# Output stage in order of weight units, conversion by halves, four more landing places, two result tiles, on eight cores

## The chip, the cores and the metric

The program runs on the 8 cores of one Trainium2 chip. Each core takes 136 of the 1088 tokens and reads all weights for itself; no core waits for another. The metric is device time in microseconds of the slowest core; the runs are given by their median.

## What is computed

One layer of a gated streaming encoder on 1088 tokens with 2048 features, in float32:

```python
h = rmsnorm(x, norm_g)
xa, za, v, bg, cg, zb, ga, gb = split(h @ w_in)           # 6 x 1024 and 2 x 2048 columns
ya = pool_mixer(xa) * silu(za)                            # trailing means, map per channel group
yb = bg * conv3(cg * v) * silu(zb)                        # causal convolution over three tokens
merged = sigmoid(ga + b0) * (ya @ w_proj_pool) + sigmoid(gb + b1) * (yb @ w_proj_conv)
y = rmsnorm(x + merged @ w_out, final_norm_g)
```

## The kernel before

Features lie on the partitions, tokens along the free dimension. The weights come as 116 **units**, in the order of use, numbered 0 to 115. A unit is 128 output features by 2048 input features, 1 MB (the four units of the pool map have 256 KB). A step of the plan takes two units, except for the pool map, which takes one. First come four rounds of ZA, ZB, XA, CG, V, BG, MIX; then eight rounds GA, GB, AB (the two gates and the two branch projections); then OUT 0 to OUT 7, the output projection, with units 100 to 115. OUT 0 takes units 100 and 101, OUT 7 takes 114 and 115.

Each product is done in three parts to keep float32 precision. ScalarE rounds a unit to its **high** part (`weights_hi`, L595, tile `hi`, fp32r), VectorE subtracts to get the **low** part (`weights_lo`, L768, tile `lo`, bf16). TensorE multiplies the high weights with both parts of the operand (`by_hi`, L379, 272 columns) and the low weights with a bf16 copy of it (`by_lo`, L384, 136 columns). `hi` and `lo` have four places each. Only the first two steps (four units) use raw weights and `xg` = x times norm_g (`by_raw`, L373); the factor rstd comes in behind them.

SP issues all weight transfers ahead of time, one DMA per unit, into a ring of landing places: six of the tile `raw`, two in the words of `m_op` (`IN_M`, until the merged operand needs them), and one in the words of `xg` (`IN_XG`, from unit 8 to unit 99). Before it issues a unit, SP waits until the unit that had the place before has been converted. So in the output stage six places are left. All waits on SP are in order: what stands behind a wait is issued behind it.

Each engine runs its part of the plan in a fixed order. While TensorE does step s, ScalarE and VectorE convert the units of step s + 1, and finish the product of step s - 1 (`post`, `post_1`, `post_2`, `late`). In a round of the output stage VectorE adds the residual (`add_residual`, L954 and L956: low half plus x, then high half), converts the step's first unit, adds up squares (L923), and converts the second. ScalarE squares the result (L659) and scales it by final_norm_g into `yg` (L663), which lies in the words of `xg`; between these it makes the high parts.

In `project_out` a step j of 1 to 6 does both units' high products and then both units' low products:

```python
out_by_hi(w0, out[:, 0, :], K if j == 1 else 0, KD)
out_by_hi(w1, out[:, 1, :], 0, KD)
out_by_lo(w0, out[:, 0, :], 0, KD)
out_by_lo(w1, out[:, 1, :], 0, KD)
```

OUT 0 is special (it starts before the last two merged rows exist, and takes most of unit 102's high product with it). OUT 7 (`project_last`, `last_out`) goes unit by unit, and its two units land in halves and are converted in halves (L587, L760). The result tile `res` is one tile (in the words of `ya`), so that VectorE's next result waits for ScalarE's scaling of the one before (`res_scaled`).

At the end TensorE sums the squares over the partitions by products with ones (`total`: eps at L569, the sum of the squares of OUT 0 to OUT 6 at L571, the two squares of OUT 7 at L574). ScalarE guesses rstd from it (L600), VectorE refines the guess (L978 to L982) and scales `yg` in four chunks (L1047), and SP stores them (L354).

At the start SP issues norm_g (L327), x in two halves (L330) and the weights. ScalarE squares x in four chunks (L706), VectorE adds pairs of squares (L995), GpSimd makes `xg` in four chunks (L367). ScalarE's function tables are loaded where a function first needs them (Silu at L636, Sigmoid at L650).

## Time and profile before

| | |
|---|---|
| median of 3 runs | 386.42 us (385.75 to 386.56) |
| the profiled execution | 386.03 us |
| its slowest core, first to last instruction | 383.5 us |
| TensorE / VectorE / ScalarE / GpSimd busy | 94% / 84% / 72% / 2% |
| weight queue's share of the 16 DMA engines | 94.1% |
| read from HBM per core | 119.89 MB |

A span is the time of one core from its first to its last instruction; the profiled execution's own time is 2.5 us longer. A row of the timeline merges neighbouring instructions of one form: start, duration, engine, line, operation, count, and in brackets the idle time ahead of it and who ended it. Of the engines PE is TensorE's products, PEld its weight loads, DVE is VectorE, ACT is ScalarE, POOL is GpSimd, SPq is SP's queue. One product in fp32r or float32 appears as one or more instructions. A row that shows no idle time started behind the engine's own work.

### The profile page before, as it was taken

To read this page: it belongs to the slowest core of one execution; us is meant where nothing else is said; L and a number is where in the kernel's file an instruction comes from. 1 tells how busy PE (TensorE), PEld (TensorE's weight loads), DVE (VectorE), ACT (ScalarE), POOL (GpSimd) and SP (SyncE) were. 2 spreads that over 40 slices of the span, in tenths; PEclk is the share of its full clock that TensorE was granted. 3 is DMA by queue.
4 is the path that set the end of the run, shared out by engine and by line. 5 is a ranking of instruction groups with operands and counts; after the bars stand their busy time and mean duration, and the time that the engine had idled before them with its cause. 6 is when DMAs were issued, how large, how long until landed. Compare 5 with 4: busy or idle time off the path is not lost.

```text
span 383.4 us, 8501 instructions; the slowest of 8 cores (381.2 to 383.5 us)
## 1 busy us (share of the span) xinstructions
PE 358.5 (94%) x3644; PEld 348.6 (91%) x3644; DVE 321.8 (84%) x320; ACT 277.7 (72%) x329; POOL 5.9 (2%) x10
## 2 busy tenths in 40 slices
PE   2997999999999989999899998999999999899992
PEld 1997999999999989999899998989998999899991
DVE  2737979897989799989898978888989798898995
ACT  3348759866987589759977768868777878787851
POOL 3200000000000000000000000000000000000000
PEclk9999999999999999999999999999999999999997
DMA  7999999999999999999999999999999999999703
GB/s 213 317 336 338 337 339 330 350 337 326 327 352 335 340 339 338 325 346 325 344 341 339 338 337 339 324 339 339 333 334 341 335 335 342 332 333 340 259 9 116
DMA packets 18469, 121.68 MB, mean 317 GB/s; under 512 B 2304, under 2 KB 2688, under 8 KB 4352
## 3 DMA queue, kind: packets, MB, share of 16 engines
q1 hardware_dynamic: 18432, 121.15, 94.1%
q8 instruction: 28, 0.46, 0.5%
q14 instruction: 9, 0.07, 0.1%
HBM read 119.89 MB, written 1.25 MB: 316 GB/s over the span
## 4 chain that ended last, share of the span: by engine, by line
DMA 50%; PE 14%; DVE 14%; ACT 11%; issue 8%; SPq 1%; DVEq 0%; ACTq 0%
DMA raw<-w_in_dram 27%; DMA raw<-w_proj_dram 10%; PE ps L379 9%; ACT hi L595 9%; DMA raw<-w_out_dram 9%; DVE lo L768 8%; DMA xg<-w_in_dram 6%; PE ps L384 5%; DVE lo L760 1%; DVE conv L949 1%; ACT xg L663 1%; DVE ya L954 1%; DVE xg L1047 1%; DVE ya L956 0%; DVE bg L917 0%
## 5 line engine op out<-in xcount | busy, mean ns | idle before, releaser
L768 DVE TENSOR_TENSOR lo<-raw,hi 128x2048 bf16<-128x2048 f32 x82 | 187.3, 2288 | 36.0 <-ACT hi L595 35.9
L595 ACT ACTIVATE hi<-raw 128x2048 fp32r<-128x2048 f32 x82 | 156.8, 1912 | 52.2 <-DMA raw<-w_in_dram 39.4
L379 PE MATMUL ps<-x_op,hi 128*128 128x272 f32 (+2 forms) x1216 | 167.8, 293 | 6.9 <-ACT hi L595 6.8
L379 PEld LDWEIGHTS ps<-x_op,hi 128*128 128x128 f32 x1216 | 157.1, 188 | 10.5 <-ACT hi L595 9.2
L384 PE MATMUL ps<-x_bf,lo 128*128 128x136 bf16 (+2 forms) x1216 | 79.8, 224 | 0.0
L384 PEld LDWEIGHTS ps<-x_bf,lo 128*128 128x128 bf16 x1216 | 72.8, 98 | 2.7 <-DVE lo L768 0.2
L379 PE MATMUL ps<-m_op,hi 128*128 128x272 f32 x256 | 35.4, 293 | 1.6 <-ACT hi L595 1.6
L379 PEld LDWEIGHTS ps<-m_op,hi 128*128 128x128 f32 x256 | 32.9, 188 | 2.2 <-ACT hi L595 1.6
L768 DVE TENSOR_TENSOR lo<-xg,hi 128x2048 bf16<-128x2048 f32 x12 | 27.5, 2288 | 5.0 <-ACT hi L595 5.0
L768 DVE TENSOR_TENSOR lo<-in_m,hi 128x2048 bf16<-128x2048 f32 x12 | 27.4, 2286 | 3.0 <-ACT hi L595 2.9
L595 ACT ACTIVATE hi<-xg 128x2048 fp32r<-128x2048 f32 x12 | 22.9, 1912 | 8.4 <-DMA xg<-w_in_dram 8.3
L595 ACT ACTIVATE hi<-in_m 128x2048 fp32r<-128x2048 f32 x12 | 22.9, 1909 | 6.5 <-DMA in_m<-w_in_dram 5.6
L609 ACT ACTIVATE low_sum<-ps 128x272 f32<-128x272 f32 (+2 forms) x54 | 19.9, 385 | 5.4 <-PE ps L384 5.2
L379 PE MATMUL ps<-ya_op,hi 128*128 128x272 f32 x128 | 19.5, 294 | 1.4 <-issue 1.4
L379 PE MATMUL ps<-yb_op,hi 128*128 128x272 f32 x128 | 18.7, 288 | 0.0
L379 PEld LDWEIGHTS ps<-ya_op,hi 128*128 128x128 f32 x128 | 16.9, 188 | 1.6 <-issue 1.6
L379 PEld LDWEIGHTS ps<-yb_op,hi 128*128 128x128 f32 x128 | 17.1, 188 | 0.0
L384 PE MATMUL ps<-m_bf,lo 128*128 128x136 bf16 x256 | 16.9, 223 | 0.0
L373 PE MATMUL ps<-xg,raw 128*128 128x136 f32 x128 | 15.8, 286 | 0.0
L373 PEld LDWEIGHTS ps<-xg,raw 128*128 128x128 f32 x128 | 15.8, 198 | 0.0
L384 PEld LDWEIGHTS ps<-m_bf,lo 128*128 128x128 bf16 x256 | 15.1, 98 | 0.6
L995 DVE TENSOR_TENSOR lo<-lo 128x304 f32<-128x304 f32 x4 | 5.1, 1326 | 7.3 <-ACT lo L706 7.3
(102 smaller groups left out, 223.6 us busy)
## 6 DMA issues: line engine op xcount, KB each, us to landing
raw<-w_in_dram SPq DMA_DIRECT2D x58, 1024.0 KB, 20.8
raw<-w_proj_dram SPq DMA_DIRECT2D x14, 1024.0 KB, 17.9
raw<-w_out_dram SPq DMA_DIRECT2D x14, 1024.0 KB, 15.7
in_m<-w_in_dram SPq DMA_DIRECT2D x11, 1024.0 KB, 21.5
xg<-w_in_dram SPq DMA_DIRECT2D x11, 1024.0 KB, 19.8
raw<-w_out_dram SPq DMA_DIRECT2D x4, 512.0 KB, 11.8
x<-x_t_dram SPq DMA_DIRECT2D x2, 608.0 KB, 6.1
in_m<-w_proj_dram SPq DMA_DIRECT2D x1, 1024.0 KB, 19.6
```

Of the source, the lines that this page charges most:

```text
L373: return nc.tensor.matmul(out[:, 0:op.shape[1]], raw(n, k * P, (k + 1) * P), op, start=first, stop=last)
L379: return nc.tensor.matmul(out[:, 0:2 * w].rearrange("p (h n) -> p h n", h=2), hi[:, PART[n] % R_HI, k * P:(k + 1) * P], op, start=first, s ...
L384: return nc.tensor.matmul(out[:, 0:op.shape[1]], lo[:, PART[n] % R_LO, k * P:(k + 1) * P], op, start=first, stop=last)
L595: nc.scalar.activation(hi[:, n % R_HI, 0:cols], raw(w, 0, cols), ACT.Copy).then_inc(hi_made, 1)
L609: nc.scalar.activation(low_sum[:, n % 2, :, 0:w], ps[n % R_PS][:, :, w:2 * w], ACT.Copy) \
L663: nc.scalar.activation(yg[:, c0 + c, :], res[:, c, :], ACT.Copy, scale=const("final_g", c0 + c)).then_inc(res_scaled, 1)
L760: nc.vector.tensor_tensor(lo[:, n % R_LO, k0 * P:k1 * P], raw(w, k0 * P, k1 * P), f32(hi[:, n % R_HI, k0 * P:k1 * P]), ALU.subtract) \
L768: nc.vector.tensor_tensor(lo[:, n % R_LO, 0:cols], raw(w, 0, cols), f32(hi[:, n % R_HI, 0:cols]), ALU.subtract).then_inc(lo_made, 1)
L949: nc.vector.tensor_tensor(conv[:, :, :], conv[:, :, :], taps[t][:, :, :], ALU.add) \
L954: nc.vector.tensor_tensor(dst, low, source, ALU.add).then_inc(residual_added, 1)
L995: nc.vector.tensor_tensor(own[:, 0:half, :], own[:, 0:half, :], own[:, half:2 * half, :], ALU.add) \
L1047: nc.vector.tensor_tensor(own, own, r, ALU.mult).then_inc(y_made, 1)
```

## The change

- Order: OUT 1 to OUT 6 do the first unit's high and low product, then the second's.
- Halves: the last six units (110 to 115, `HALVED`) are converted in halves, on ScalarE and on VectorE, and TensorE waits for the half that it needs. As before only 114 and 115 land in halves.
- Places: two in the words of `x_op` (`IN_X`, from units 104 and 105 on; SP waits for GB 7), two in the words of `ya_op` and its neighbours (`IN_Y`, from 108 and 109 on; SP waits for AB 7).
- Results: `res` becomes two tiles that alternate (`ya`, `mixed`). The square of OUT 6 goes to a tile of its own (`square_end`), and TensorE sums it over the partitions with two products of its own, instead of VectorE adding it to the others. In OUT 7 the first unit's low product goes to the same PSUM place as its high one, so VectorE sums it with two instructions and not three.
- Start: SP issues the first half of x ahead of norm_g; the last chunk of `xg` is made by ScalarE in four instructions instead of GpSimd.
- Tables: Silu is loaded ahead of the first conversion, Sigmoid behind BG 3; in the first two steps ScalarE converts both units ahead of the step's own results.

The core of the diff:

```diff
-    IN_M, IN_XG = (R_RAW, R_RAW + 1), R_RAW + 2
-    JOINS = {IN_XG: UNITS_OF[EARLY + 2][0]}
+    HALVED = [w for j in range(NJ - 3, NJ) for w in UNITS_OF[STEP["OUT", j]]]
+    LAND_HALVED = HALVED[-2:]
+    IN_M, IN_XG, IN_X, IN_Y = (R_RAW, R_RAW + 1), R_RAW + 2, (R_RAW + 3, R_RAW + 4), (R_RAW + 5, R_RAW + 6)
+    JOINS = {IN_XG: UNITS_OF[EARLY + 2][0], IN_X[0]: UNITS_OF[STEP["OUT", 2]][0], IN_X[1]: UNITS_OF[STEP["OUT", 2]][1],
+             IN_Y[0]: UNITS_OF[STEP["OUT", 4]][0], IN_Y[1]: UNITS_OF[STEP["OUT", 4]][1]}
...
-        res, square, square_sum = ya, zb, zb_silu
+        res, square, square_sum, square_end = (ya, mixed), zb, zb_silu, bg
...
         def _(sp):
-            sp.dma_start(consts[:, 0:KD], consts_in[:, 0:KD]).then_inc(norm_g_landed, 16)
             for c in range(2):
                 half = slice(c * KD // 2, (c + 1) * KD // 2)
                 sp.dma_start(x[:, half, :], x_t[:, half, :]).then_inc(x_landed[c], 16)
+                if c == 0:
+                    sp.dma_start(consts[:, 0:KD], consts_in[:, 0:KD]).then_inc(norm_g_landed, 16)
...
+                if w == JOINS[IN_X[0]]:
+                    sp.wait_ge(unit_done, units_done("GB", NJ - 1))
+                if w == JOINS[IN_Y[0]]:
+                    sp.wait_ge(unit_done, units_done("AB", NJ - 1))
...
-            for c, (k0, n) in enumerate(X_CHUNKS):
+            for k0, n in X_CHUNKS[:-1]:
                 g = const("norm_g", k0, n).rearrange("p (k n) -> p k n", n=1).broadcast_to([P, n, TOK])
...
                     out_by_hi(w0, out[:, 0, :], K if j == 1 else 0, KD)
+                    out_by_lo(w0, out[:, 0, :], 0, KD)
                     out_by_hi(w1, out[:, 1, :], 0, KD)
-                    out_by_lo(w0, out[:, 0, :], 0, KD)
                     out_by_lo(w1, out[:, 1, :], 0, KD)
...
                 for k in range(k0, k1):
+                    if w in HALVED and k in (0, KD // 2):
+                        pe.wait_ge(*half_made(w, 0 if k == 0 else 1, first_hi_made, hi_made))
                     m = by_hi(w, out, k, m_op[:, k, :, :], k == 0)
...
-            pe.wait_ge(res_square_added, NJ - 2)
+            pe.wait_ge(res_square_added, NJ - 3)
             nc.tensor.matmul(total, ones[:, :], eps_part[:, 0:MAIN], start=True, stop=False)
             for c in range(2):
                 nc.tensor.matmul(total, ones[:, :], square_sum[:, c, :], start=False, stop=False)
+            pe.wait_ge(res_squared, NJ - 1)
+            for c in range(2):
+                nc.tensor.matmul(total, ones[:, :], square_end[:, c, :], start=False, stop=False)
...
+            for k in range(X_CHUNKS[-1][0], KD):
+                nc.scalar.activation(xg[:, k, :], x[:, k, :], ACT.Copy, scale=const("norm_g", k)) \
+                    .then_inc(xg_end_made, 1)
...
+            nc.scalar.activation(table_warm[:, :], ones[:, 0:1], ACT.Silu)
...
-                for w in units[:1]:
+                at_once = 1 if s >= EARLY else 2
+                for w in units[:at_once]:
                     weights_hi(w)
...
+                if after == ("BG", NG - 1):
+                    nc.scalar.activation(table_warm[:, :], ones[:, 0:1], ACT.Sigmoid)
...
-                if w in LAST_UNITS:
+                if w in HALVED:
                     dve.wait_ge(unit_done, SPLIT[n - R_LO] + 1)
                     for h, (k0, k1) in enumerate(HALVES):
-                        dve.wait_ge(last_hi_made, 2 * (w - LAST_UNITS[0]) + h + 1)
+                        dve.wait_ge(*half_made(w, h, first_hi_made, hi_made))
...
-                    if i > 0:
-                        dve.wait_ge(res_scaled, 2 * i)
+                    if i > 1:
+                        dve.wait_ge(res_scaled, 2 * i - 2)
...
             def last_out():
                 n = PRODUCT["OUT", NJ - 1]
-                dve.wait_ge(res_scaled, 2 * NJ - 2)
...
+                dve.wait_ge(res_scaled, 2 * NJ - 4)
+                dve.wait_ge(unit_done, w0 + 1)
+                add_residual(own[:, 0, :], high[:, 0, :], low[:, 0, :], x[:, KD - 2, HALO:TOK], NJ)
```

## Rows read from the trace of the kernel before

**Rows 1.** the page's header

```profile
span 383.4 us, 8501 instructions; the slowest of 8 cores (381.2 to 383.5 us)
```

**Rows 2.** all cores: span, mean granted TensorE clock

```profile
core 0: 383.5 us, clock 0.993
...
core 7: 383.4 us, clock 0.994
```

**Rows 3.** windows of core 0: PE, PEld, DVE, ACT, POOL busy, PEclk, DMA share, GB/s

```profile
2.00:4.00 2.00, 0.03 (x1) 0.00 (x0) 0.00 (x0) 0.22 (x2) 0.00 (x0) 1.00 0.82 81
...
33.50:321.00 287.50, 281.78 (x2927) 275.56 (x2928) 254.60 (x245) 221.37 (x257) 0.00 (x0) 1.00 1.00 336
...
321.00:374.25 53.25, 51.62 (x549) 49.83 (x548) 47.36 (x47) 39.51 (x47) 0.00 (x0) 1.00 0.80 268
```

**Rows 4.** timeline of core 0, output stage: start, us, engine, line, operation, idle before

```profile
330.02 4.54 DVE L768 TENSOR_TENSOR lo<-raw,hi 128x2048 bf16<-128x2048 f32 x2
...
362.04 1.92 ACT L595 ACTIVATE hi<-raw 128x2048 fp32r<-128x2048 f32 x1 [0.60 <-DMA raw<-w_out_dram]
...
363.99 2.29 DVE L768 TENSOR_TENSOR lo<-raw,hi 128x2048 bf16<-128x2048 f32 x1 [0.79 <-ACT hi L595]
...
364.01 2.28 PE L379 MATMUL ps<-m_op,hi 128*128 128x272 f32 x16 [0.68 <-ACT hi L595]
...
368.00 2.25 PE L379 MATMUL ps<-m_op,hi 128*128 128x272 f32 x16
...
371.03 2.25 PE L379 MATMUL ps<-m_op,hi 128*128 128x272 f32 x16
...
373.12 1.12 PE L384 MATMUL ps<-m_bf,lo 128*128 128x136 bf16 x16
```

**Rows 5.** timeline of core 7, output stage

```profile
330.25 2.28 DVE L768 TENSOR_TENSOR lo<-raw,hi 128x2048 bf16<-128x2048 f32 x1
...
331.34 1.91 ACT L595 ACTIVATE hi<-raw 128x2048 fp32r<-128x2048 f32 x1 [1.16 <-DMA raw<-w_out_dram]
...
336.60 2.29 DVE L768 TENSOR_TENSOR lo<-raw,hi 128x2048 bf16<-128x2048 f32 x1 [0.21 <-ACT hi L595]
...
373.00 1.12 PE L384 MATMUL ps<-m_bf,lo 128*128 128x136 bf16 x16
```

**Rows 6.** timeline of core 0, the tail

```profile
371.92 0.43 DVE L954 TENSOR_TENSOR ya<-ps,x 128x272 f32<-128x272 f32 x1
...
374.07 0.45 PE L569 MATMUL ps<-eps_part,ones 128*128 128x136 f32 x2
...
374.36 0.63 PE L571 MATMUL ps<-zb_silu,ones 128*128 128x136 f32 x4
...
375.46 0.30 DVE L971 TENSOR_TENSOR ya<-ps,ya 128x136 f32<-128x136 f32 x1
...
376.17 0.50 PE L574 MATMUL ps<-zb,ones 128*128 128x136 f32 x2 [0.38 <-ACT zb L697]
...
376.70 0.28 ACT L600 ACTIVATE rstd<-ps 128x136 f32<-128x136 f32 x1 [0.29 <-PE ps L574]
```

**Rows 7.** windows of half a us on core 0, where the transfers end

```profile
361.50:362.00 0.50, 0.50 (x6) 0.50 (x5) 0.50 (x1) 0.00 (x0) 0.00 (x0) 1.00 0.82 303
...
366.50:367.00 0.50, 0.50 (x12) 0.50 (x10) 0.47 (x2) 0.00 (x0) 0.00 (x0) 1.00 0.06 22
```

**Rows 8.** timeline of core 0: the start, and SP and TensorE ahead of the output stage

```profile
0.74 0.37 SPq L327 DMA_DIRECT2D consts<-consts_dram  x1
...
7.58 5.37 POOL L367 TENSOR_TENSOR xg<-x,consts 128x608 f32<-128x608 f32 x4 [6.48 <-DMA x<-x_t_dram]
...
29.17 1.28 ACT L636 ACT_TABLE_LOAD   x1
...
302.43 19.24 SPq L347 DMA_DIRECT2D raw<-w_out_dram  x6
...
316.77 1.25 PE L379 MATMUL ps<-ya_op,hi 128*128 128x272 f32 x8
```

More of the change, by code:

```diff
@@ L168, in hybrid_stream_step @@
         lo = tile("lo", [R_LO, UNIT_COLS], BF16)
+        with nc.sbuf_tensor("in_x", [P, 2 * UNIT_COLS], F32) as in_x:
+            pass
         x_op = tile("x_op", [KD, 2, TOK], F32R)
         x_bf = tile("x_bf", [KD, TOK], BF16)
+        with nc.sbuf_tensor("in_y", [P, 2 * UNIT_COLS], F32) as in_y:
+            pass
         ya_op = tile("ya_op", [KE, 2, MAIN], F32R)
@@ L227, in raw @@
         def raw(w, a, b):
-            if SLOT[w] in IN_M:
-                at = IN_M.index(SLOT[w]) * UNIT_COLS
-                return in_m[:, at + a:at + b]
+            for places, words in ((IN_M, in_m), (IN_X, in_x), (IN_Y, in_y)):
+                if SLOT[w] in places:
+                    at = places.index(SLOT[w]) * UNIT_COLS
+                    return words[:, at + a:at + b]
             return in_xg[:, a:b] if SLOT[w] == IN_XG else raw_tile[:, SLOT[w], a:b]
@@ L307, in parts_made, with half_made @@
             return PART[w] + 1
+        def half_made(w, h, first, whole):
+            return (first, HALVED.index(w) + 1) if h == 0 else (whole, parts_made(w))
         def place_free(w):
@@ L523, in out_by_lo @@
             def out_by_lo(w, out, k0, k1):
-                pe.wait_ge(lo_made, parts_made(w))
+                if w not in HALVED:
+                    pe.wait_ge(lo_made, parts_made(w))
                 for k in range(k0, k1):
+                    if w in HALVED and k in (0, KD // 2):
+                        pe.wait_ge(*half_made(w, 0 if k == 0 else 1, first_lo_made, lo_made))
                     m = by_lo(w, out, k, m_bf[:, k, :], k == KD - 1)
@@ L695, in last_out @@
                     if c == 0:
[L696 to L698 removed]
+                        act.wait_ge(res_square_added, NJ - 3)
+                    own = res[(NJ - 1) % 2][:, c, :]
+                    nc.scalar.activation(square[:, c, :], own, ACT.Square).then_inc(res_squared, 1)
+                    nc.scalar.activation(yg[:, KD - 2 + c, :], own, ACT.Copy,
                                          scale=const("final_g", KD - 2 + c)).then_inc(res_scaled, 1)
@@ L743, in _ @@
                     post(*after)
-                for w in units[1:]:
+                if after == ("BG", NG - 1):
+                    nc.scalar.activation(table_warm[:, :], ones[:, 0:1], ACT.Sigmoid)
+                for w in units[at_once:]:
                     weights_hi(w)
@@ L920, in post_2 @@
                     merge(i)
-                if kind == "OUT" and 0 < i < NJ - 1:
+                if kind == "OUT" and 0 < i < NJ - 2:
                     dve.wait_ge(res_squared, i + 1)
```

79 lines of the change are left out of this document (42 added, 37 removed).

## The prediction

> **What bounds the kernel now.** First the page's header, then the windows by stage: which is idle, an engine or the transfers? Between 33.5 and 321 us TensorE is busy for 281.78 of 287.50 us, and the DMA share is 1.00 at 336 GB/s [rows 3]. The two are matched there, so work saved on any engine in that stretch only waits for the next weight unit. What can shorten the run is the start of the stream and the end, where the share falls to 0.80.
>
> Second, the view of all cores. The metric is the slowest core, and two stand at its top, core 0 with 383.5 and core 7 with 383.4 us, where the lowest has 381.2 [rows 1, 2]. A gain that only one of them has is worth 0.1 us, so both are worked out.
>
> Third, the timeline of the output stage on each. One unit in the last step takes 371.03 - 368.00 = 3.03 us of TensorE, some 2.1 for the high weights and 0.9 for the low ones [rows 4]. On core 0 TensorE still meets waits: at 364.01 it had been idle for 0.68 us, for unit 113, whose weights landed at 362.0 [rows 4]. On core 7 it hardly waits after unit 103, which landed at 331.3 [rows 5]. So core 0 is bound by late landings and core 7 by TensorE's own work from 333 us on.
>
> Fourth, the timeline of the tail. TensorE is through with the weights at 374.07, yet ScalarE's first guess of rstd starts only at 376.70 [rows 6]. Those 2.63 us are not TensorE's: VectorE comes to the sum of OUT 6 at 371.92, ScalarE squares and scales it out of the one result tile, and only then may VectorE overwrite that tile; the last sum starts at 375.46, 1.39 us after its product.
>
> **The change, part by part.** *Unit-wise order.* Now a step does high, high, low, low, so a late second unit stops TensorE while the first unit's low product could run. On core 0: low weights of unit 102 are ready at 330.02 + 2.27 = 332.29 (half of the pair of 4.54) [rows 4], where TensorE will wait for them, since VectorE's order does not change. From there it has the low product of 102 (0.9) and thirteen units of 3.03: 332.33 + 0.9 + 39.4 = 372.6, against 374.07 now, if no later unit makes it wait (0.04 is the hand-over). Unit 113 would be reached at 332.33 + 0.9 + 10 x 3.03 = 363.5; it lands at 362.0 and a half takes some 1.0 of ScalarE's 1.92, so it is ready at 363.1 [rows 4]. Core 0 gains 1.5 us.
>
> On core 7: unit 102 low ready at 330.25 + 2.28 = 332.53; high 103 ready at 331.34 + 1.91 = 333.25, covered by the low product of 102; low 104 ready at 336.60 + 2.29 = 338.89, where TensorE stands at 338.7 [rows 5]. With some 0.2 us each for this wait and a like one at 107, and 0.1 at 104: 332.57 + 0.9 + 13 x 3.03 + 0.4 = 373.3, against 373.00 + 0.95 = 373.95 now (0.95 is 374.07 - 373.12 on core 0) [rows 4, 5]. Core 7 gains 0.65 us: it had little waiting to lose. The alternation of high and low weights is what the last step does already, so its price is in the 3.03.
>
> *Conversion by halves of units 110 to 113.* The second half starts an instruction of its own on ScalarE and on VectorE. I take 0.1 us per unit and engine, between 0 and 0.3. VectorE is the engine to watch: from the low weights of 113 at 363.99 to the sum of OUT 6 at 371.92 it has no gap [rows 4, 6], and TensorE's OUT 7 waits for the sum of OUT 5 inside that chain. Starting by halves at 363.1 instead of 363.99 the chain ends 0.9 earlier, at 371.0, still ahead of TensorE's 372.6; the margin at OUT 7's start is only some 0.2 us on core 0. If it is gone, a late unit 113 costs what it is late.
>
> *Two result tiles, square of OUT 6 apart.* VectorE no longer waits for ScalarE's scaling. From 371.0 it needs the sum of OUT 6 (two instructions of 0.43) and three small sums (some 0.33 each: 0.30 and a hand-over) and is ready for the last one at about 372.9, behind TensorE's last product on core 0 and well before it on core 7. ScalarE squares and scales OUT 6 meanwhile (some 1.1) and has the last square at about 374.0; TensorE asks for it 1.6 us after the weights, at 374.2. What is late next is TensorE itself: the reduction over partitions adds two products of OUT 6's square, so after the weights come eps (0.29 for two instructions), four and again four (0.54 each by the pace of 374.36), and two and two (0.27 each) with 0.2 for the last to drain: 2.1 us to the guess, against 2.63 [rows 6]. Saved: 0.5 us, between 0.3 (if the last square is late by 0.2) and 0.9 (if the products hide before the weights' end, which the program's order forbids). The second tile is free by then: the gate stage that used it ended before the output stage.
>
> *Four landing places.* SP now waits for GB 7 before unit 104 and for AB 7 before unit 108. Queued behind these waits on SP are all later units and the two tail transfers. GB 7 is through when AB 7 starts, at 316.77; units 100 to 105 are issued from 302.43 to 321.67, so 104 goes out at about 317.5 already now [rows 8]. The wait costs nothing, and from 108 on the issues come four units earlier. Earlier issue does not make bytes move faster where the share is 1.00 [rows 3]: I take 0, between +0.4 (a gain) and a loss that is the third rival.
>
> *norm_g behind x.* SP issues x 0.37 us plus a gap earlier [rows 8], but the weights' issues stand where they stood. The stream gains between 0 (norm_g's small packets merely move) and 0.43 (they had delayed x by their whole issue); From 2 to 4 us the share is 0.82 at only 81 GB/s [rows 3], so something small does hold the engines there; but the weights' issue times do not move. I take 0.15. GpSimd's fourth multiply, a quarter of 5.37 us, goes to ScalarE as four small scalings [rows 8]. TensorE's raw products cover that: they run until the first converted unit lands.
>
> *Early tables.* The Silu load of 1.28 us at 29.17 [rows 8] and the first unit pair's order let TensorE start its second converted unit up to 1.7 us earlier, the Sigmoid load is moved ahead of a conversion and may cost as much. Both lie in front of a stretch where DMA share is 1.00 for 287 us [rows 3]: I take 0. If that cover were gone, they would be worth 1.7 us either way.
>
> **Sum.** Core 0: 1.5 + 0.5 = 2.0, 383.5 becomes 381.5. Core 7: 0.65 + 0.5 = 1.15, 383.4 becomes 382.25 [rows 2]. Core 7 now sets the time, and the slowest span falls by 383.5 - 382.25 = 1.25 us; with the start's 0.15 it is 1.4. The profiled execution took 386.03 us, 0.39 under the median of the runs (386.42); it becomes 384.6, and the median 386.42 - 1.4 = **385.0 us**. About 0.2% (0.77 us) is what a measurement of this kernel can tell from no change: faster begins below 385.65.
>
> **The rivals.** *First: the low weights take the place of the high ones as the wait.* A unit's low weights are ready 2.3 us after its high ones, and the high product takes only 2.1 [rows 4]; VectorE, at 47.36 of 53.25 us in this stage, has no room to be early. For: the wait for unit 102 on core 0 and those for 104 and 107 on core 7 are already in my sum. If such a wait or a late landing takes core 7's 0.65, the tail's 0.5 is left: 386.42 - 0.5 = 385.9, no change that can be told. Chance 0.22.
>
> *Second: the stream moves as well.* If the start gains its 0.43 us, every landing and with it both cores' unit 103 is earlier: 385.0 - 0.4 = 384.6; with core 7 at core 0's gain of 2.0, 386.42 - 2.0 - 0.4 = 384.0. Chance 0.1.
>
> *Third, the slower one: the deeper queue lets the fast DMA engines run away from the slow one.* A unit has landed when all sixteen have brought their part. They end far apart now: at 361.5 the share is 0.82, and at 366.5 one of sixteen (0.06) is still at work [rows 7], a spread of over 5 us. With four more units in the queue the fast ones may take bandwidth for later units. It decides once unit 113 lands later than the 0.2 us of margin, the 1.4 gained and another 0.8, so from 2.4 us on. A spread half as large again, 2.6 us more, gives 385.0 + 2.6 - 0.2 = 387.4. Against: the long stretch, most of it with seven to nine places, runs at a full share and 336 GB/s [rows 3], and the places that the output stage loses against it are what the change gives back. Chance 0.08. The Trainium skill, in DMA: Bandwidth & Descriptors, section Queues, rings and completion order, says that each engine consumes its descriptors in ring order. By that rule a later unit can't pass an earlier one on the slow engine, the spread costs nothing, and the time stays at 385.0; no row of this trace shows the order within an engine.
>
> The forecast keeps 0.60.
>
> **Range and chances.** 383.9 to 386.3: from the second rival's better end to the first rival's 385.9 with 0.4 for the run-to-run spread of the three runs. Faster 0.70 (the forecast and the second rival), within 0.2% 0.22, slower 0.08.
>
> **What would show it.** In the new profile: TensorE on core 7 ends its weights near 373.3 and on core 0 near 372.6; the wait before a step's second unit is gone and a wait for low weights stands at OUT 1; from the end of the weights to the guess 2.1 us; VectorE's last sum follows its product within 0.3 us; core 7, not core 0, is the slowest at about 382.2; the units of the output stage land when they did, though issued some 12 us earlier. Wrong would be: landings after 331 us that moved by more than 0.4 us, a wait at OUT 7 for the sum of OUT 5, or a stage before 321 us that comes out longer.

## The result and the profile after

The changed kernel took **384.01 us** (median; six runs from 383.04 to 384.65) against 386.07 us for the kernel before, measured beside it (seven runs, 385.06 to 387.05). The ratio is 0.9939, interval 0.9923 to 0.9954, so 1.8 to 3.0 us faster. The forecast was 1.4 us, 386.42 to 385.0. So the direction was right and the size too small. In many runs here part of the cores show a lowered granted clock (in a seventh run of the changed kernel, of 416.33 us, cores 0 to 3 had 0.83 to 0.90); such runs stay out of the medians and ratios, and such cores out of the means further down.

The profiled execution took 384.65 us, the slowest of its six. It is 1.38 us under the profiled execution of before (386.03). Of this, 0.8 us is the slowest span (383.5 to 382.7), and 0.58 us lies outside every core's span (386.03 - 383.5 = 2.53 before, 384.65 - 382.7 = 1.95 after). The mean span of the eight cores fell by only 0.33 us, from 382.31 to 381.98: the profiled execution is a long one of the changed kernel, whose other five have means of 380.6 to 381.1.

The view of all cores after answers to [rows 2]:

```profile
core 0: 382.5 us, clock 0.994
core 1: 382.7 us, clock 0.995
...
core 7: 381.1 us, clock 0.997
```

Core 7, which the forecast makes the slowest at 382.25, came out second lowest. Cores 1 and 4 stand at the top. Which core is late is another one in each execution.

The windows of core 0 after answer to [rows 3] (columns as there), and three more stretches stand among them:

```profile
2.00:4.00 2.00, 0.03 (x1) 0.00 (x0) 0.00 (x0) 0.22 (x2) 0.00 (x0) 1.00 0.80 212
0.00:33.50 33.50, 25.83 (x174) 24.68 (x175) 15.45 (x18) 18.10 (x27) 4.36 (x9) 1.00 0.93 294
20.00:33.50 13.50, 13.50 (x113) 13.50 (x113) 7.89 (x8) 10.24 (x13) 0.00 (x0) 1.00 1.00 333
33.50:321.00 287.50, 280.77 (x2918) 273.94 (x2916) 253.91 (x245) 220.22 (x258) 0.00 (x0) 1.00 1.00 336
100.00:200.00 100.00, 95.64 (x985) 93.18 (x984) 90.78 (x94) 77.85 (x95) 0.00 (x0) 1.00 1.00 337
321.00:374.25 53.25, 51.52 (x554) 50.16 (x553) 47.84 (x54) 40.76 (x55) 0.00 (x0) 1.00 0.79 266
```

The same three stretches of core 0 in the kernel before:

```profile
0.00:33.50 33.50, 22.85 (x163) 21.30 (x163) 14.86 (x18) 15.83 (x22) 5.93 (x10) 1.00 0.91 288
20.00:33.50 13.50, 11.15 (x92) 10.73 (x90) 5.22 (x7) 8.32 (x11) 0.00 (x0) 1.00 0.98 335
100.00:200.00 100.00, 96.81 (x1006) 94.59 (x1004) 90.18 (x96) 78.16 (x94) 0.00 (x0) 1.00 1.00 337
```

Two readings. First, TensorE is 2.35 us busier between 20 and 33.5 us, the stretch at which the early tables and the second unit at once aim (no run has them alone), and 1.17 us less busy between 100 and 200, at the same DMA share. Over the eight cores the means are +1.21 (12.21 to 13.42) and -1.39 us (97.01 to 95.62): what TensorE gains at the start it spends waiting for the same stream later. Second, the rate over the first 33.5 us rises from 288 to 294 GB/s, the mean of the eight cores from 291.9 to 295.9. That is 0.134 MB more landed (4.0 x 33.5), or 0.40 us of a stream of 336 GB/s. The stream has this lead at 33.5 us. In the kernel before it was missing on four cores (0, 2, 5, 6: 286 to 289 GB/s), while the others already had 295 to 297. The lead does not show at the output stage: the first product of OUT 0 starts at 323.18 us in the mean of the eight cores, and at 322.61 before, 0.57 us later. A stage before 321 us that comes out longer was one of the forecast's own signs of being wrong; with one execution of each kernel, of which the later one was long, it can't be told from chance.

The timeline of core 0 after, output stage, answers to [rows 4]:

```profile
322.99 2.01 PE L403 MATMUL ps<-m_op,hi 128*128 128x272 f32 x14
...
325.95 2.02 PE L403 MATMUL ps<-m_op,hi 128*128 128x272 f32 x14 [0.95 <-ACT hi L632]
...
333.29 1.12 PE L408 MATMUL ps<-m_bf,lo 128*128 128x136 bf16 x16 [0.78 <-DVE lo L814]
```

The forecast's wait for the low weights of unit 102 is there, 0.78 us. It stands on all eight cores, with 0.56 to 0.79 us, and it is the last wait of the stage on each of them: from there TensorE runs on to the end. In OUT 0, where the order did not change, a wait for high weights stands on five cores (0.16 to 0.95 us; 0.95 on core 0 in the lines above). So waits were moved more than removed: from the first product of OUT 0 to eps TensorE's waits of 0.15 us and more come to 1.01 us in the mean of the eight cores, before and after. The waits for unit 113 and for OUT 7, which were feared, do not occur. Units go out earlier through the four places, and the stream ends when it did: on core 0 it moves 155 GB/s between 363 and 365 us before, and 123 after. The page's DMA issues (KB each, median us from issue to landing) show the earlier issue:

```profile
raw<-w_out_dram SPq DMA_DIRECT2D x10, 1024.0 KB, 22.0
...
in_y<-w_out_dram SPq DMA_DIRECT2D x2, 1024.0 KB, 24.8
in_x<-w_out_dram SPq DMA_DIRECT2D x4, 512.0 KB, 25.7
```

The kernel before had these:

```profile
raw<-w_out_dram SPq DMA_DIRECT2D x14, 1024.0 KB, 15.7
...
raw<-w_out_dram SPq DMA_DIRECT2D x4, 512.0 KB, 11.8
```

The halves wait 14 us longer in the queue: an earlier issue turned into a longer queue.

The tail of core 0 after, timeline, answers to [rows 6]:

```profile
371.13 0.43 DVE L1000 TENSOR_TENSOR ya<-ps,x 128x272 f32<-128x272 f32 x1
...
373.41 0.45 PE L600 MATMUL ps<-eps_part,ones 128*128 128x136 f32 x2
...
373.69 0.30 DVE L1019 TENSOR_TENSOR mixed<-ps,mixed 128x136 f32<-128x136 f32 x1 [0.40 <-PE ps L408]
373.70 0.63 PE L602 MATMUL ps<-zb_silu,ones 128*128 128x136 f32 x4
374.02 0.32 ACT L735 ACTIVATE zb<-mixed 128x136 f32<-128x136 f32 x1 [0.41 <-DVE mixed L1019]
...
374.16 0.63 PE L605 MATMUL ps<-bg,ones 128*128 128x136 f32 x4
...
374.62 0.63 PE L608 MATMUL ps<-zb,ones 128*128 128x136 f32 x4
375.29 0.28 ACT L637 ACTIVATE rstd<-ps 128x136 f32<-128x136 f32 x1 [0.66 <-PE ps L608]
```

From the end of the weights (373.41) to the guess (375.29) it takes 1.88 us. On the other cores it is 1.87 or 1.88, and before it was 2.62 to 2.67. The last square is ready at 374.34, before TensorE asks for it at 374.62, so TensorE is the only bound here. On the cores where OUT 6 is summed later, the margin is gone: on core 4 the last square ends at 375.02 and TensorE asks for it at 375.03.

### The profile page after: what moved, and what is told of

The parts are those of the page before. It is cut to its first block, busy times and chain, and to the rows that moved or that the text cites. A ratio compares the mean times of both kernels' runs of the same rounds, so it can differ in the third digit from the quotient of the medians.

```text
span 382.7 us, 8517 instructions; the slowest of 8 cores (380.6 to 382.7 us)
## 1 busy us (share of the span) xinstructions
PE 359.8 (94%) x3648; PEld 350.0 (91%) x3648; DVE 320.8 (84%) x322; ACT 279.1 (73%) x339; POOL 4.4 (1%) x9
## 4 chain that ended last, share of the span: by engine, by line
DMA 57%; PE 16%; DVE 11%; ACT 10%; issue 4%; SPq 2%; DVEq 0%; ACTq 0%
DMA raw<-w_in_dram 27%; DMA raw<-w_proj_dram 10%; PE ps L403 10%; DVE lo L814 8%; ACT hi L632 8%; DMA in_m<-w_in_dram 7%; DMA in_y<-w_out_dram 7%; DMA xg<-w_in_dram 5%; PE ps L408 5%; SPq L371 1%; DVE window L852 1%; DVE xg L1095 1%; ACT L789 0%; ACT window L711 0%; ACT diff L687 0%
## 5 line engine op out<-in xcount | busy, mean ns | idle before, releaser
L814 DVE TENSOR_TENSOR lo<-raw,hi 128x2048 bf16<-128x2048 f32 x74 | 169.1, 2289 | 32.9 <-ACT hi L632 30.6
L632 ACT ACTIVATE hi<-raw 128x2048 fp32r<-128x2048 f32 x74 | 141.5, 1912 | 51.5 <-DMA raw<-w_in_dram 42.3
L403 PE MATMUL ps<-m_op,hi 128*128 128x272 f32 x256 | 36.2, 293 | 0.6 <-ACT hi L632 0.6
L408 PE MATMUL ps<-m_bf,lo 128*128 128x136 bf16 x256 | 17.9, 223 | 0.9 <-DVE lo L814 0.8
L397 PEld LDWEIGHTS ps<-xg,raw 128*128 128x128 f32 x128 | 16.7, 208 | 0.9 <-DMA raw<-w_in_dram 0.9
L397 PE MATMUL ps<-xg,raw 128*128 128x136 f32 x128 | 17.0, 298 | 0.6 <-DMA raw<-w_in_dram 0.6
L426 PE MATMUL ps<-lo,ones 128*128 128x152 f32 x16 | 5.4, 490 | 5.6 <-DVE lo L1043 5.6
## 6 DMA issues: line engine op xcount, KB each, us to landing
in_x<-w_out_dram SPq DMA_DIRECT2D x4, 512.0 KB, 25.7
```

Of the source, the lines that this page charges most:

```text
L397: return nc.tensor.matmul(out[:, 0:op.shape[1]], raw(n, k * P, (k + 1) * P), op, start=first, stop=last)
L403: return nc.tensor.matmul(out[:, 0:2 * w].rearrange("p (h n) -> p h n", h=2), hi[:, PART[n] % R_HI, k * P:(k + 1) * P], op, start=first, s ...
L408: return nc.tensor.matmul(out[:, 0:op.shape[1]], lo[:, PART[n] % R_LO, k * P:(k + 1) * P], op, start=first, stop=last)
L426: m = nc.tensor.matmul(total, ones[:, :], x_square[:, c % R_SQUARE, k, :], start=False, stop=k0 + k == KD - n // 2 - 1)
L632: nc.scalar.activation(hi[:, n % R_HI, 0:cols], raw(w, 0, cols), ACT.Copy).then_inc(hi_made, 1)
L814: nc.vector.tensor_tensor(lo[:, n % R_LO, 0:cols], raw(w, 0, cols), f32(hi[:, n % R_HI, 0:cols]), ALU.subtract).then_inc(lo_made, 1)
```

## The experiments

**How they are compared.** Besides ratios, where there are any, I use the mean span over pairs of neighbouring cores whose granted clock was above 0.968 (called undisturbed), all runs of a kernel together; "±" is the standard error with pairs taken as independent. Measurements on three more chips, without any such pair, stand at the end. The kernel before on the same chip is always the partner:

| chip | kernel | pairs | mean span, us | against before |
|---|---|---|---|---|
| A | before | 22 | 381.14 ± 0.19 | |
| A | the change | 13 | 379.88 ± 0.21 | -1.26 ± 0.28 |
| A | the change with the old order | 14 | 379.92 ± 0.23 | -1.22 ± 0.30 |
| A | the change without the four places | 20 | 380.17 ± 0.18 | -0.97 ± 0.26 |
| A | before with the new start | 13 | 380.65 ± 0.22 | -0.49 ± 0.29 |
| B | before | 23 | 380.34 ± 0.13 | |
| B | the change with the old start | 18 | 379.02 ± 0.14 | -1.32 ± 0.19 |
| B | the change with one result tile | 18 | 379.69 ± 0.20 | -0.65 ± 0.24 |
| C | before | 44 | 385.67 ± 0.18 | |
| C | the change | 24 | 383.89 ± 0.19 | -1.78 ± 0.26 |

**The whole change again.** First on chip A:

> The changed kernel itself, on the chip on which the next three run, so that each part can be taken from it. If the clock is granted in full, 2.4 us under the kernel before (384.0 against 386.1 to 386.4) by what was measured; 1.4 us under it by the forecast. If TensorE's clock is lowered over the long stretch, so that it has no waits in the output stage, the unit-wise order and the separate square cost what they add to TensorE's own work, 0.4 and 0.4 us, and the kernel is no faster or up to 0.8 us slower.

By the mean span it was 1.26 ± 0.28 us under the kernel before, near the forecast's 1.4 and far from 2.4. Then on chip C:

> The changed kernel once more. If the first measurement was the change's true size on any chip: the mean span over undisturbed pairs of cores 1.8 us or more under the kernel before's, as the sum of the start's 0.5 and the rest's 1.3 also gives. If the start adds nothing and the first measurement was large by the chance of which core was late: 1.2 to 1.4 us under it, with 1.88 us from the weights to the first guess of rstd (2.6 in the kernel before), and a wait for the low weights of unit 102 on every undisturbed core. If the clock is lowered on all cores over the long stretch: no gain, 0 to 0.8 us slower.

Here the ratio was 0.9929 (0.9899 to 0.9959), and the mean span was 1.78 ± 0.26 us lower, as if the first measurement were the true size. The two chips differ by 0.52 ± 0.38, which may be chance. The slowest core stood as far above its run's mean span as before (1.83 us before, 1.80 after, over the runs with all eight cores undisturbed), so no gain lies in the spread of the cores on this chip. The two chips together, weighted by their errors, give **1.54 ± 0.19 us** of span. The tail took 1.87 or 1.88 us on all eight profiled cores. The wait for unit 102 stood on six of them (0.42 to 0.78), and on two a high wait came in its place, which the expectation ("on every undisturbed core") missed.

The rest lies outside the spans. A run's time less its slowest span was 2.04 us in the mean for the kernel before (67 runs, 16 of them above 2.2) and 1.82 us for the changed one (15 runs, none above 1.95): 0.22 us more for the change. But the kernel with the new start alone and the one with the old start have 1.8 too. They share no edit, so this is not shown to come from a part of the change; it may belong to how the kernel before was run. It stays open.

**The start alone.** The kernel before with norm_g behind the first half of x, four scalings on ScalarE, two units at once and early tables:

```diff
-sp.dma_start(consts[:, 0:KD], consts_in[:, 0:KD]).then_inc(norm_g_landed, 16)
 for c in range(2):
     sp.dma_start(x[:, half, :], x_t[:, half, :]).then_inc(x_landed[c], 16)
+    if c == 0:
+        sp.dma_start(consts[:, 0:KD], consts_in[:, 0:KD]).then_inc(norm_g_landed, 16)
...
+at_once = 1 if s >= EARLY else 2
-for w in units[:1]:
+for w in units[:at_once]:
     weights_hi(w)
```

> The kernel before with only the start's part of the change (norm_g behind x, four scalings on ScalarE, tables loaded early, two units at once). The forecast: 0.15 us faster, bounds 0 and 0.43. If the start carries what was gained beyond the forecast: 1.0 us faster or more. If the early work of TensorE only takes clock away later: slower by up to 1.4 us, which a chip with a lowered clock had shown.

Measured: -0.49 ± 0.29 us. The opposite edit, the change with the old start:

> The changed kernel with the start of the kernel before. If the start carries 0.56 us, as its part alone had shown on four undisturbed cores: 0.5 to 0.6 us slower than the changed kernel, so 1.8 us under the kernel before by the slowest core and 0.6 us by the mean over undisturbed cores. By the forecast's 0.15 us: 2.2 us under the kernel before by the slowest core, 1.0 us by the mean. If all that was gained beyond the forecast were the start's: 1.2 us under it by the slowest core.

Measured: ratio 0.9969 (0.9923 to 1.0015), and -1.32 ± 0.19 us by the mean span, nearest to the expectation that gives the start the least. The whole change was not run on chip B; against its -1.54 ± 0.19 on the two other chips the start is then worth 0.22 ± 0.27. The two estimates agree within their errors, at some 0.35 ± 0.2, beside the 0.40 that the bytes of the first 33.5 us give. Both speak against a gain of 1.2 us by the start; 0.15 is not excluded.

**The old order in the changed kernel.**

```diff
 out_by_hi(w0, out[:, 0, :], K if j == 1 else 0, KD)
-out_by_lo(w0, out[:, 0, :], 0, KD)
 out_by_hi(w1, out[:, 1, :], 0, KD)
+out_by_lo(w0, out[:, 0, :], 0, KD)
 out_by_lo(w1, out[:, 1, :], 0, KD)
```

> The changed kernel with the kernel before's order in OUT 1 to OUT 6: high, high, low, low. The forecast's theory: it loses the order's gain of 0.65 us on the core that sets the time, so 0.65 us slower than the changed kernel, with waits for a step's second high weights back. Rival, that the order gains nothing because the alternation of high and low weights costs TensorE 0.4 us over the stage: the same as the changed kernel or 0.4 us faster.

Measured: the same as the changed kernel (379.92 ± 0.23 and 379.88 ± 0.21). The high waits are back, on core 6 in the timeline so:

```profile
331.47 2.27 PE L403 MATMUL ps<-m_op,hi 128*128 128x272 f32 x16 [1.32 <-ACT hi L632]
...
350.12 2.15 PE L403 MATMUL ps<-m_op,hi 128*128 128x272 f32 x15 [0.21 <-ACT hi L632]
```

Over the four undisturbed cores of each profile TensorE waits 0.73 to 1.53 us in this stage, and 0.27 to 0.96 in the changed kernel beside it. So the waits did shrink, by 0.4 us in the mean (1.10 to 0.74), and the mean span over all runs did not move: the rival, that the order gains nothing, holds within 0.3 us, and 0.65 lies two errors away. The profiles can't say more: from the first product of OUT 0 to eps the four cores take 50.08 us with the old order and 49.31 in the changed kernel, but the start alone, with the old order too, takes 49.41 on the same cores.

**Without the four places.** `JOINS` holds only `IN_XG`, and SP's two waits are gone.

> The changed kernel without the four more places (nine places fewer by four in the output stage, as in the kernel before). The forecast: 0, the issues are later and the landings are not. Rival, that the deeper queue carries the extra gain: 0.5 to 1.0 us slower than the changed kernel, with landings of units 102 to 113 later by as much. Rival, that the deeper queue delays units: up to 0.5 us faster.

Measured: 0.29 ± 0.28 us slower than the changed kernel. That is not to be told from nothing. The slower rival, a deeper queue that delays units, gets no support.

**One result tile.**

```diff
-res, square, square_sum, square_end = (ya, mixed), zb, zb_silu, bg
+res, square, square_sum, square_end = (ya, ya), zb, zb_silu, bg
...
-if i > 1:
-    dve.wait_ge(res_scaled, 2 * i - 2)
+if i > 0:
+    dve.wait_ge(res_scaled, 2 * i)
```

> The changed kernel with one result tile, the square of OUT 6 still in a place of its own. By the forecast's theory VectorE waits again for the scaling of OUT 6 before it may overwrite the tile, the last sum comes late, and from the end of the weights to the first guess of rstd it takes 2.4 to 2.6 us again instead of 1.88: 0.5 to 0.8 us slower than the changed kernel. Rival, that the wait is over in time because OUT 6 itself is summed earlier than before, and the tail's gain is the separate square's alone: 1.9 us from the weights to the guess, and no difference in time.

In its trace the tail took 1.87 to 1.89 us on six cores, and 2.14 and 2.41 on two: 0.1 us more in the mean than 1.88. Core 0, timeline:

```profile
368.11 0.43 DVE L1000 TENSOR_TENSOR ya<-ps,x 128x272 f32<-128x272 f32 x1
...
370.12 0.30 DVE L1000 TENSOR_TENSOR ya<-ps,x 128x136 f32<-128x136 f32 x1 [1.09 <-ACT xg L700]
...
370.92 0.45 PE L600 MATMUL ps<-eps_part,ones 128*128 128x136 f32 x2
...
371.65 0.32 ACT L735 ACTIVATE zb<-ya 128x136 f32<-128x136 f32 x1 [0.26 <-DVE ya L1019]
...
372.13 0.63 PE L608 MATMUL ps<-zb,ones 128*128 128x136 f32 x4
```

VectorE does wait 1.09 us for the scaling again. But the last square ends at 371.97, and TensorE asks for it at 372.13: the wait is covered. It is covered because the sum of OUT 6 starts 2.81 us before eps. On core 4, whose last high weights had waited 0.91 us for their landing, it starts only 2.04 us before:

```profile
367.98 0.43 DVE L1000 TENSOR_TENSOR ya<-ps,x 128x272 f32<-128x272 f32 x1
...
370.02 0.45 PE L600 MATMUL ps<-eps_part,ones 128*128 128x136 f32 x2
...
371.52 0.32 ACT L735 ACTIVATE zb<-ya 128x136 f32<-128x136 f32 x1 [0.26 <-DVE ya L1019]
...
371.89 0.50 PE L608 MATMUL ps<-zb,ones 128*128 128x136 f32 x2 [0.26 <-ACT zb L735]
...
372.43 0.28 ACT L637 ACTIVATE rstd<-ps 128x136 f32<-128x136 f32 x1 [0.29 <-PE ps L608]
```

The eight cores make a plain rule. With the sum 2.81 to 2.87 us ahead of eps the tail takes 1.87 or 1.88; with 2.56 it takes 1.89, with 2.32 it takes 2.14, with 2.04 it takes 2.41. Below some 2.6 us every tenth that the sum is late is a tenth in the tail. With two tiles there is no such slope: in the profile of the changed kernel the sum is 1.48 to 2.28 us ahead on the eight cores, and every tail is 1.87 or 1.88. Core 4 of the changed kernel has the shortest lead:

```profile
372.34 0.43 DVE L1000 TENSOR_TENSOR ya<-ps,x 128x272 f32<-128x272 f32 x1
...
373.82 0.45 PE L600 MATMUL ps<-eps_part,ones 128*128 128x136 f32 x2
...
375.69 0.28 ACT L637 ACTIVATE rstd<-ps 128x136 f32<-128x136 f32 x1 [0.38 <-PE ps L608]
```

The rule comes from one chain, the time from the start of OUT 6's sum to the end of the last square. It takes 4.19 to 4.21 us on all cores of the kernel before (371.92 to 376.12 on core 0) and 3.86 or 3.87 with one tile (367.98 to 371.84 on core 4). With two tiles it takes 2.68 on cores 4, 5 and 7, where VectorE hardly waits (372.34 to 375.02 on core 4). From the last square to the guess it takes some 0.58 more. The tail is the chain plus 0.58 less the lead of the sum, or the 1.88 of TensorE's own products if that is longer: 4.20 + 0.58 - 2.13 = 2.65 before; with one tile 3.86 + 0.58 - 2.04 = 2.40 on core 4, where 2.41 is measured; with two 2.68 + 0.58 - 1.48 = 1.78 on core 4, so 1.88.

What shortened the chain can be told from this. The 0.34 us that the one-tile kernel has already are one small sum of VectorE (five in OUT 7 and not six, as the first unit's low product shares the place of its high one). The rest is the second tile. The separate square shortens nothing in the chain with one tile: from OUT 6's sum to the next sum it takes 2.00 us before, with VectorE's addition of the square between them, and 2.01 in the one-tile kernel without it. In the kernel before the addition, the second line here, ends at 373.76, ahead of the scaling for which the next sum has to wait in any case:

```profile
373.20 0.69 ACT L663 ACTIVATE xg<-ya,consts 128x136 f32<-128x136 f32 x2
373.32 0.44 DVE L923 TENSOR_TENSOR zb_silu<-zb_silu,zb 128x272 f32<-128x272 f32 x1 [0.50 <-ACT zb L659]
...
373.92 0.30 DVE L965 TENSOR_TENSOR ya<-ps,x 128x136 f32<-128x136 f32 x1 [0.16 <-ACT xg L663]
```

With two tiles VectorE has no such wait in which the addition could hide, so the square apart may pay there; two tiles without it were not run.

So the rival has the time right for six cores of eight in that execution, by the early sum of OUT 6, but not its reason, the separate square. In the one-tile kernel's own execution the tile would have saved 0.1 us in the mean. With the leads of the changed kernel's profile (mean 1.90) the chain of one tile gives 2.54, so the tile is worth some 0.7 there, an estimate, and the forecast's reason holds.

By the mean span this kernel was 0.67 ± 0.24 us slower than the change with the old start beside it. The tail of the one profiled execution explains 0.1 of that. In the profiles the output stage of the one-tile kernel begins 0.5 us later (321.2 and 320.7, means of eight cores), in a part where the two differ only in the start. The first 33.5 us say the opposite: 298.1 GB/s in the mean of the eight cores with the new start, 294.8 with the old. Both pairs of profiles with the old and the new start thus show an earlier stream and a later output stage. This speaks for a start that costs, and the start alone on chip A speaks for one that gains; the runs do not settle it.

**TensorE as the only bound.** On one more chip the clock was granted at 0.81 or 0.82 in the mean from 20 to 182 us on all cores, and at 1.00 behind that. Three of the kernels fell on it:

> The kernel before with the start of the change alone: x ahead of norm_g, the last chunk of xg on ScalarE, the early tables, both units first in the first two steps. The change gave 2.3 us where 1.4 were forecast (of which 0.15 for the start). Theory S, the start shifts the whole stream and the 0.9 us missing come from there: 385.0 us, ratio 0.997, and the output stage begins about 1 us earlier. Theory O, the start only reaches the first product earlier and the stream absorbs it: within 0.15% of before (386.1), the output stage begins when it did.

> The changed kernel with the order of before in OUT 1 to OUT 6 (both high products, then both low ones), all else as changed. By the prediction's sum the order is worth 0.65 us on core 7 and 1.5 on core 0, so 384.7 to 385.5 us, ratio 0.996 to 0.998. If the halves and the places already remove the waits for the second unit, the order is worth nothing or costs: then 383.7 to 384.0 us, ratio 0.994, since in OUT 1 TensorE would no longer stand 0.6 to 0.8 us for the low weights of unit 102.

> The changed kernel without the four added landing places (six places in the output stage, as before). Theory P, the deeper queue lets the landings of the output stage come earlier, and that is the part that was taken as nothing: 384.9 us, ratio 0.997, TensorE waits in the output stage for high weights again. Theory O, TensorE's own work binds from unit 103 on and landings don't: 384.0 us, ratio 0.994, no waits after OUT 1.

All three were slower than the kernel before, which none of the expectations had: the start alone 1.0037 (1.0025 to 1.0049), the change with the old order 1.0036 (1.0024 to 1.0048), the change without the places 1.0055 (1.0043 to 1.0067). The windows of core 0 with the start alone show that there was no wait to lose:

```profile
33.50:182.00 148.50, 148.50 (x1365) 147.12 (x1364) 121.91 (x127) 99.94 (x121) 0.00 (x0) 0.81 1.00 332
...
331.00:377.00 46.00, 46.00 (x500) 45.47 (x499) 43.02 (x40) 36.31 (x41) 0.00 (x0) 1.00 0.84 274
```

TensorE is busy without a gap, at the full clock in the output stage, so its own work can be read. From the first product of OUT 0 to eps it takes 47.89 us with the old order (start alone and old order, 15 of 16 cores, the other 47.90) and 48.27 us unit by unit (all eight cores without the places): the alternation costs **0.38 us** over the stage. From eps to the guess it takes 1.51 us with the tail of before (381.79 to 383.30):

```profile
381.79 0.45 PE L575 MATMUL ps<-eps_part,ones 128*128 128x136 f32 x2
...
382.54 0.72 PE L580 MATMUL ps<-zb,ones 128*128 128x136 f32 x4
...
383.30 0.28 ACT L606 ACTIVATE rstd<-ps 128x136 f32<-128x136 f32 x1 [0.29 <-PE ps L580]
```

With the separate square it takes 1.87 (383.13 to 385.00):

```profile
383.13 0.45 PE L595 MATMUL ps<-eps_part,ones 128*128 128x136 f32 x2
...
383.88 0.63 PE L600 MATMUL ps<-bg,ones 128*128 128x136 f32 x4
...
384.34 0.63 PE L603 MATMUL ps<-zb,ones 128*128 128x136 f32 x4
...
385.00 0.28 ACT L632 ACTIVATE rstd<-ps 128x136 f32<-128x136 f32 x1 [0.66 <-PE ps L603]
```

That is **0.36 us** for four more products. Together the change carries 0.74 us of added work at the end; between the start alone and the change without places the ratios lie 0.0018 apart, 0.7 us of 391.7, with an interval of 0.5 us on each side for either ratio. The old order should then have cost 0.36 more than the start alone and cost nothing more, which lies within these intervals. Why the start alone costs 1.4 us here was not found: no profile of the kernel before on this chip exists.

**Runs that told nothing of the change.** On one chip, the first four, where the kernel before took 414.1 us:

> The kernel before with the start of the change alone: x ahead of norm_g, the last chunk of xg on ScalarE, the early tables, both units first in the first two steps. The change gave 2.3 us where 1.4 were forecast (of which 0.15 for the start). Theory S, the start shifts the whole stream and the 0.9 us missing come from there: 385.0 us, ratio 0.997, and the output stage begins about 1 us earlier. Theory O, the start only reaches the first product earlier and the stream absorbs it: within 0.15% of before (386.1), the output stage begins when it did.

> The changed kernel without the four added landing places (six places in the output stage, as before). Theory P, deeper queue lets the landings of the output stage come earlier, and that is the part that was taken as nothing: 384.9 us, ratio 0.997, TensorE waits in the output stage for high weights again. Theory O, TensorE's own work binds from unit 103 on and landings don't: 384.0 us, ratio 0.994, no waits after OUT 1.

> The changed kernel with the order of before in OUT 1 to OUT 6 (both high products, then both low ones), all else as changed. By the prediction's sum the order is worth 0.65 us on core 7 and 1.5 on core 0, so 384.7 to 385.5 us, ratio 0.996 to 0.998. If the halves and the places already remove the waits for the second unit, the order is worth nothing or costs: then 383.7 to 384.0 us, ratio 0.994, since in OUT 1 TensorE would no longer stand 0.6 to 0.8 us for the low weights of unit 102.

> The changed kernel with the start of before (norm_g ahead of x, four chunks of xg on GpSimd, tables where first needed). Theory S: 384.9 us, ratio 0.997. Theory O: 384.0 us, ratio 0.994, as the changed kernel.

They took 414.0 (start alone), 414.5 (without the places), 413.9 (old order) and 413.0 us (old start): none of the expectations can be judged, as all eight cores of the profiled executions show clocks of 0.83 to 0.92, and TensorE has no wait in the output stage. On another, where the kernel before took 408.9 us:

> The kernel before with the start of the change alone: x ahead of norm_g, the last chunk of xg on ScalarE, the early tables, both units first in the first two steps. At a granted clock near full speed, theory S, the start shifts the whole stream and the 0.9 us that the forecast missed come from there: 385.1 us, ratio 0.997, the output stage begins about 1 us earlier. Theory O, the stream absorbs it: ratio 0.999 to 1.001. (On a chip whose clock stood at 0.81 from 20 to 180 us the same kernel took 1.0037 of before; if the clock is low here too, the ratio is near that.)

> The changed kernel with the order of before in OUT 1 to OUT 6 (both high products, then both low ones). By the prediction's sum the order is worth 0.65 us on core 7 and 1.5 on core 0, so 384.7 to 385.5 us, ratio 0.996 to 0.998. If halves and places already remove the waits for the second unit, it is worth nothing: 383.7 to 384.0 us, ratio 0.994, and no wait of 0.6 to 0.8 us for low weights in OUT 1.

> The changed kernel without the four added landing places. Theory P, the deeper queue brings the landings of the output stage earlier, and that was wrongly taken as nothing: ratio 0.997, waits for high weights in the output stage. Theory O, TensorE's own work binds from unit 103 on: ratio 0.994, no wait after OUT 1.

> The changed kernel with one result tile again (VectorE waits for ScalarE's scaling of the result before). By the prediction two tiles and the square apart are worth 0.5 us (0.3 to 0.9): here the time from the end of the weights to the guess of rstd is 2.4 us or more instead of 1.9, the ratio 0.9955. If VectorE's sums are hidden anyway, 0.994 and 1.9 us.

They took 410.0, 408.9, 409.6 and 411.0 us, with clocks of 0.85 to 0.94 and no wait in the output stage either. One reading is kept: on cores 4 to 7, at 0.92 to 0.94, the last two kernels took the same 48.27 us from OUT 0 to eps as above, and the one-tile kernel had its tail in 1.87 us, as TensorE is late enough there for the sum of OUT 6.

## Why the prediction came out as it did

**The step that failed is the size of two terms of the sum.** The order was taken at 0.65 us and gave 0.04 ± 0.31; the tail was taken at 0.5 and gave 0.77. The start, taken at 0.15, may have been low as well (some 0.35 ± 0.2). The mechanisms, earlier work in the tail, a low wait in place of the high ones and a small lead of the stream over the first 33.5 us, are in the traces. That 1.4 lies near the 1.54 ± 0.19 of two chips is luck in part, as the first error goes against the others.

- **The tail: forecast 0.5, measured 0.77** (2.65 to 1.88 in the mean of the eight cores). The step failed at "four and again four (0.54 each by the pace of 374.36)". 0.54 is the time of four weight loads; four products follow each other at 0.46 (373.70, 374.16, 374.62). Three fours at 0.54 instead of 0.46 are 0.24 too much, which is the 2.1 against 1.88. The cause was right: with the leads of the changed kernel the second tile is what keeps the last square in time. VectorE makes four small sums ahead of the last, and not three, so it is ready at 373.29 on core 0 and not at 372.9; that is still 0.40 us before TensorE's last product ends.
- **The order: forecast 0.65 on the core that sets the time, measured 0.04 ± 0.31.** From the first product of OUT 0 to eps core 0 went from 51.04 to 50.42 us and core 7 from 50.54 to 49.61; the forecast had 49.6 and 49.9, so it was near on core 7 and 0.8 too short on core 0. But the mean of eight cores only went from 50.14 to 49.92, because cores 0 and 7 were two of the three longest of that one execution. The gain of a late core was read as the gain of the kernel. And "its price is in the 3.03" is true of the new stage's length, yet left out the 0.38 us by which the alternation lengthens it where TensorE never waits. That this price takes back the 0.4 us of shorter waits is not shown: on chip A's undisturbed cores TensorE is busy for 48.94 us of the stage with the old order and for 48.58 in the changed kernel.
- **The start: forecast 0.15, bounds 0 and 0.43.** The bytes give 0.40, the two experiments 0.49 ± 0.29 and 0.22 ± 0.27, so the value taken was probably low. SP's issue of x moved only by the 0.43 us of norm_g's, but on core 0 ScalarE squares x's first half 1.75 us earlier. The timeline of before:

```profile
7.46 1.31 ACT L706 ACTIVATE lo<-x 128x608 f32<-128x608 f32 x2 [5.23 <-DMA x<-x_t_dram]
```

  The timeline of after:

```profile
5.71 1.31 ACT L744 ACTIVATE lo<-x 128x608 f32<-128x608 f32 x2 [3.47 <-DMA x<-x_t_dram]
```

  Over the eight cores it is 1.77 us in the mean. So norm_g held x up by more than its issue, which was the upper bound taken.
- **Tables at 0: not contradicted.** TensorE's 1.2 us at the start are given back between 100 and 200 us under a DMA share of 1.00. No run has the tables alone.
- **Places at 0: not contradicted** (0.29 ± 0.28), with the halves 14 us longer in the queue. The third rival, slower, did not show: no wait on a late unit behind 102 remains. The forecast named the Trainium skill, DMA: Bandwidth & Descriptors, section Queues, rings and completion order, by which each engine consumes its descriptors in ring order; it took from this that the spread costs nothing. The trace agrees so far as the halves came in time after 25.7 us of queueing.
- **Halves at 0.1 per unit:** in the sum they had no part; two halves take 2.00 us on ScalarE and 2.35 on VectorE, where a whole unit takes 1.92 and 2.29, so 0.08 and 0.06. The margin feared at OUT 7 held; the sum of OUT 6 starts at 371.13, forecast 371.0.
- **Outside the spans: taken as unchanged.** It fell by 0.58 us between the two profiled executions and by 0.22 us in the mean, for a reason that stays open.

Tail 0.77, start some 0.35 and order some 0.0 make 1.1 of the 1.54 ± 0.19 us of span that two chips show; the places may hold 0.3. If the 0.22 outside the spans is the change's as well, the total is 1.76 us, at the lower end of the first measurement's 1.8 to 3.0 us and inside the 1.6 to 3.9 that the ratio on chip C leaves. What of its middle value lies above that no run accounts for. **No version beat the change:** as far as the runs can tell the old order and the old start are as fast, within 0.3 us.

## What to carry to other kernels

Where the metric is the slowest of many cores, work a gain out on the mean of all cores as well: a late core of one execution mixes its own bad luck into the term, and the next execution has another late core. An edit that shortens waits by adding work to the same engine (0.38 us for the alternation, 0.36 for four products) is free only while the waits are there; on a chip where TensorE was the bound the same edits were 0.74 us of work and some 0.7 us of time. Before a gain is put down to one of several edits to a chain, add the chain up from rows for each version: here that gave the tail of every core within 0.02 us. And read a pace from the distance between the starts of successive groups, not from the busy time of one of them.

## What was not expected of the hardware

In the kernel before, the first 33.5 us fell into two groups: 286 to 289 GB/s on cores 0, 2, 5 and 6, and 295 to 297 on cores 1, 3, 4 and 7. In each pair of neighbouring cores (0 and 1, 2 and 3, 4 and 5, 6 and 7) one was slow, by 6 to 10 GB/s. The change with the old start on chip B shows the same, with 7 to 11 GB/s in each pair, and other cores slow (1, 2, 4 and 6). With norm_g behind the first half of x the pairs lie 3 to 8 GB/s apart in the changed kernel, where all eight had 292 to 300, and 0 to 3 in the one-tile kernel on chip B; on chip C the changed kernel had only 282 to 294. The windows do not show why the small transfer ahead delayed one core of a pair and not the other.

One kernel's mean span differed by 5 us from chip to chip at a clock above 0.968 (380.3, 381.1 and 385.7 us for the kernel before), three times the effect measured here, so only kernels of one chip may be compared.
